# Score additions after the score products, and constants on fewer partitions, in a two-block transformer kernel

## The edit

The selector, the decay rows, their selector and the gates' bias rows are declared on 8, 36 or 40 partitions in place of 128, so that their matmuls contract over 8, 36 or 40. The clearing of the 128-partition row ahead of the head norm (one `memset` in each layer of the first block) goes. In the scores of a pair the product of queries and keys comes first and opens the PSUM group; the additions follow and the last of them closes it, and the wait for the position bias moves with them.

```diff
--- before.py
+++ after.py
@@ -229,8 +229,8 @@
         cond = sb("cond", [P, DC, COND + 32])
         ident = sb("ident", [P, P])
         ones = sb("ones", [P, P])
-        row_of_b = sb("row_of_b", [P, NH, P], F32R)
-        row_of = row_of_b.bitcast(F32)
+        row_of_b = sb("row_of_b", [BIAS_K, NH, P], F32R)
+        row_of = row_of_b[0:NH].bitcast(F32)
         causal = sb("causal", [P, TT, T], F32R)
         anti = sb("anti", [P, TT, T], F32R)
         ident_r = sb("ident_r", [P, P], F32R)
@@ -245,7 +245,7 @@
         mod_post = sb("mod_post", [P, 2, DC, 2])
         g_rows = sb("g_rows", [P, 4 * DEPTH, HD])
         gate_bias = sb("gate_bias", [4 * ML_H, 2 * DEPTH])
-        bias_parts = sb("bias_parts", [P, NT], F32R)
+        bias_parts = sb("bias_parts", [BIAS_K, NT], F32R)
         small = sb("small", [P, 200])
         att = sb("att", [P, 16])
         eps = sb("eps", [P, 1])
@@ -290,8 +290,8 @@
         expert_y_lo = rounded("expert_y_lo", 2048, 2, NT)
         expert_sel_t = rounded("expert_sel_t", 3328, 2 * P)
         ML_LO, ML_K = 32, 32 + ML_H
-        ml_both = rounded("ml_both", Y_AT, 2, 2 * T)
-        row_of_r = rounded("row_of_r", Y_AT + 4 * T, ML_H, P)
+        ml_both = rounded("ml_both", Y_AT, 2, 2 * T, parts=ML_K)
+        row_of_r = rounded("row_of_r", Y_AT + 4 * T, ML_H, P, parts=ML_K)
         ring = [view(at, UNIT) for at in [6400 + i * UNIT for i in range(6)] + [14848 + i * UNIT for i in range(2)]]
 
         def raw_of(seg, it, j):
@@ -672,7 +672,7 @@
                                       qk[:, part * BC:(part + 1) * BC, t * P:(t + 1) * P]) for t in range(TT) for part in range(2)])
             spread(heads_step, sb_units[6:8])
             fox = attend("soft", [dict(heads(v_fx, hh, pr, t),
-                                       add=[(row_of[:, 2 * pr + hh, :], rows[:, 3, 0:(t + 1) * P], None),
+                                       add=[(row_of[:, 2 * pr + hh, :], rows[0:NH, 3, 0:(t + 1) * P], None),
                                             (ident_r[:, :], causal[:, t, 0:(t + 1) * P], None)]) for hh, pr, t in order], ys=y_fx)
             gates_fx = []
             for dt in range(2):
@@ -880,7 +880,7 @@
             before = second_layer(l, before, ctx_turned[0])
 
 
-        rows_at, bias_at = view(PROB_AT, NH, P), view(PROB_AT + 1024, NT)
+        rows_at, bias_at = view(PROB_AT, NH, P)[0:BIAS_K], view(PROB_AT + 1024, NT)[0:BIAS_K]
         params = [(cols[:, :], a["cols"]), (ident[:, :], a["ident"])]
 
         later = [(x_tm[:, TT:2 * TT, :], a["ctx_2"][0].rearrange("(t p) d -> p t d", p=P)), (rows_at[0:NH], a["row_of"]), (rows_at[32:BIAS_K], a["row_of"]),
@@ -1890,8 +1890,6 @@
                     dve.wait_ge(half_saved[1], st.at["half1"])
                     if st.rope:
                         dve.wait_ge(pv_done, st.at["item"])
-                    if st.rows is not None:
-                        settled(nc.vector.memset(st.rows[:, 3, :], 0.0))
                 if 1 <= j <= t // TT:
 
                     pair = range(TT * (j - 1), TT * j)
@@ -2748,15 +2746,15 @@
                     adds = len(pair[0][0]["add"])
                     n_add = T if adds and nk > T else nk
                     pe.wait_ge(exp_done, k0 + i)
+                    for lo, hi in ([(0, nk)] if n_add == nk else [(0, n_add), (n_add, nk)]):
+                        for e, z in pair:
+                            ins = mm(z[:, lo:hi], e["q"], e["k"][:, lo:hi], start=lo == 0, stop=not adds)
                     for j in range(adds):
                         for e, z in pair:
                             lhs, rhs, ready = e["add"][j]
                             if ready is not None:
                                 pe.wait_ge(bias_ready, ready)
-                            mm(z[:, 0:n_add], lhs, rhs, start=j == 0, stop=False)
-                    for lo, hi in ([(0, nk)] if n_add == nk else [(0, n_add), (n_add, nk)]):
-                        for e, z in pair:
-                            ins = mm(z[:, lo:hi], e["q"], e["k"][:, lo:hi], start=lo == 0 and not adds, stop=hi == nk)
+                            ins = mm(z[:, 0:n_add], lhs, rhs, start=False, stop=j == adds - 1)
                     ins.then_inc(scores_done, 2)
 
                 def turn(i):
```

## The program it belongs to

```python
def forgetting_attention(q, k, v, log_f):
    cum_f = lax.cumsum(log_f, axis=log_f.ndim - 1)
    ...
        z = jnp.einsum('bhqd,bhkd->bhqk', qb, kb).astype(jnp.float32) * scale
        decay = cum_f[:, :, t0:kv_len, None] - cum_f[:, :, None, :kv_len]
        logits = jnp.where(k_pos <= q_pos, z + decay, -jnp.inf)
        p = jax.nn.softmax(logits, axis=-1)
...
def na_latent(q, k, v, kc, vc, rpb):
    ...
        s_win = jnp.einsum('bqhd,brqjhd->bhqrj', q_row, k_win).astype(jnp.float32) * scale + bias.astype(jnp.float32)
        s_ctx = jnp.einsum('bqhd,bshd->bhqs', q_row, kc).astype(jnp.float32) * scale
        p = jax.nn.softmax(jnp.concatenate([s_win..., s_ctx], axis=-1), axis=-1)
...
def mlstm_scan(q, k, v, ig, lf, state):
    ...
        logd = jnp.where(tril, b[..., :, None] - b[..., None, :] + igc[..., None, :], -jnp.inf)
...
    g_sb, g_fx = jnp.split(jax.nn.sigmoid(gate_pre + b_gate[l]), 2, axis=-1)
```

## Where the time went without the edit

| | before |
|---|---|
| median of 3 runs | 2794.92 us |
| the three runs | 2798.73, 2794.66, 2794.92 us |
| profiled execution, its time and its span | 2798.73 us, 2796.9 us |
| TensorE matmul busy | 2645.4 us (95%), 14804 instructions |
| VectorE busy | 1679.1 us (60%) |
| ScalarE busy | 1375.4 us (49%) |
| GpSimd busy | 93.3 us (3%) |
| mean granted TensorE clock | 0.981 |

### Profiler output for the unedited kernel

The page is one execution under the profiler, slowest core; times in us unless marked ns, Lnnn a source line. Parts: engine busy times, 40 slices in busy tenths (PEclk is TensorE's granted clock), DMA queues, the critical chain, the costliest instruction groups (busy, mean ns, idle before and its releaser), DMA issues.

```text
span 2796.9 us, 40664 instructions
## 1 busy us (share of the span) xinstructions
PE 2645.4 (95%) x14804; PEld 2149.8 (77%) x14804; DVE 1679.1 (60%) x2557; ACT 1375.4 (49%) x2245; POOL 93.3 (3%) x104
## 2 busy tenths in 40 slices
PE   8999999998999999899999999999999899989998
PEld 7768888676888888688876777777777678667997
DVE  5654445656998998354644545553454456455776
ACT  5544435554777776434335344432333544445654
POOL 2000001000000000000000100000000110010000
PEclk9999999999999999899999999999999899999999
DMA  7438795334999997322322213444552234334464
GB/s 225 134 122 265 246 304 160 125 121 166 316 333 323 322 325 266 98 68 68 87 82 58 68 57 102 148 147 136 151 161 74 83 113 121 90 99 127 141 185 143
DMA packets 352459, 444.88 MB, mean 159 GB/s; under 512 B 19616, under 2 KB 197920, under 8 KB 352288
## 3 DMA queue, kind: packets, MB, share of 16 engines
q1 hardware_dynamic: 349792, 435.44, 49.3%
q0 software_dynamic: 2208, 6.79, 0.8%
q10 hardware_dynamic: 288, 0.36, 0.0%
HBM read 441.48 MB, written 1.05 MB: 158 GB/s over the span
## 4 chain that ended last, share of the span: by engine, by line
PE 79%; DVE 8%; ACT 7%; issue 5%; DMA 1%; ACTq 0%; DVEq 0%
PE ps L2412 20%; PE ps L2440 15%; PE ps L2399 15%; PE ps L2453 7%; PE ps L2444 4%; ACT w_hi L1055 2%; PE ps L2461 2%; PE ps L2649 2%; PE ps L2770 2%; PE ps L2759 2%; PE ps L2477 1%; PE ps L2790 1%; DVE w_lo L1572 1%; PE ps L2756 1%; DVE att L2113 1%
## 5 line engine op out<-in xcount | busy, mean ns | idle before, releaser
L1572 DVE TENSOR_TENSOR w_lo<-raw,w_hi 128x1024 fp32r<-128x1024 f32 (+1 forms) x578 | 683.1, 1198 | 508.9 <-ACT w_hi L1055 445.2
L1055 ACT ACTIVATE w_hi<-raw 128x1024 fp32r<-128x1024 f32 (+1 forms) x578 | 585.7, 1030 | 251.8 <-PE ps L2412 119.2
L2440 PE MATMUL ps<-w_hi,h_hi 128*128 128x512 f32 (+1 forms) x992 | 403.3, 409 | 11.5 <-DVE h_lo L2025 3.9
L2440 PE MATMUL ps<-w_hi,h_lo 128*128 128x512 f32 (+1 forms) x992 | 380.1, 385 | 0.0
L2399 PE MATMUL ps<-h_hi,w_hi 128*128 128x256 f32 (+1 forms) x1008 | 301.4, 324 | 16.4 <-ACT w_hi L1055 11.3
L2453 PE MATMUL ps<-w_lo,h_hi 128*128 128x512 f32 (+1 forms) x992 | 298.2, 384 | 0.0
L2399 PE MATMUL ps<-h_lo,w_hi 128*128 128x256 f32 (+1 forms) x1008 | 296.7, 320 | 0.0
L2399 PEld LDWEIGHTS ps<-h_hi,w_hi 128*128 128x128 f32 x1008 | 192.2, 191 | 49.4 <-ACT w_hi L1055 15.3
L2440 PEld LDWEIGHTS ps<-w_hi,h_hi 128*128 128x128 f32 x992 | 188.5, 190 | 47.7 <-issue 11.2
L2453 PEld LDWEIGHTS ps<-w_lo,h_hi 128*128 128x128 f32 x992 | 183.3, 188 | 39.5
L2440 PEld LDWEIGHTS ps<-w_hi,h_lo 128*128 128x128 f32 x992 | 187.9, 189 | 29.2 <-issue 1.0
(11 more groups left out here) (303 smaller groups left out, 4219.3 us busy)
## 6 DMA issues: line engine op xcount, KB each, us to landing
raw<-in_w_in SPq DMA_DIRECT2D x196, 512.0 KB, 3.7
arena<-in_w_mod SPq DMA_DIRECT2D x96, 512.0 KB, 5.7
raw<-in_w_up SPq DMA_DIRECT2D x88, 512.0 KB, 4.6
raw<-in_w_gu_exp SPq DMA_DIRECT2D x64, 512.0 KB, 5.5
arena<-in_w_gu_exp SPq DMA_DIRECT2D x64, 512.0 KB, 4.9
arena<-in_w_gu_exp SPq DMA_DIRECT2D x64, 384.0 KB, 4.0
arena<-in_w_dn_exp SPq DMA_DIRECT2D x48, 512.0 KB, 6.2
raw<-in_w_gu_dense SPq DMA_DIRECT2D x44, 512.0 KB, 7.9
```

Source lines behind the costliest of these rows:

```text
L1055: nc.scalar.activation(w_hi[:, half, 0:n], place[:, 0:n], ACT.Copy).then_inc(seg.sig.hi_ready, 1)
L1572: nc.vector.tensor_tensor(w_lo[:, half, 0:n], place[:, 0:n], w_hi[:, half, 0:n].bitcast(F32), ALU.subtract).then_inc(seg.sig.lo_ready, 1)
L2440: ins = mm(ps[:, 2 * h + p % 2, 0:width], x[:, k + c, p * P:(p + 1) * P], wh[:, c * width:(c + 1) * width], start=opens and c == 0 and x i ...
```

## A guess before measuring

TensorE, busy for 2645.4 of 2796.9 us, was taken to bound the kernel. From 2794.92 us, 0.5 us for the selector and 0.2 us for the memsets were subtracted, giving about 2794.2 us, range 2790.5 to 2798.5.

## On the chip

Slower: a run takes 1.0% more time than it did.

The change makes the kernel slower: 2824.79 us against 2795.59 us (with a fourth run of the kernel before), a ratio of 1.0103 with a 95% interval of 1.0092 to 1.0115, or about 29 us. The profiled execution took 2821.74 us.

A forecast was written before the change was run, and what follows sets the result against it.

The forecast's parts named there:

- Half the partitions is worth at most 0.03 us per product, so the change gains about 0.5 us.: 64 selector products on TensorE, 8 partitions in place of 128: 2 us at 0.03 us each, about 0.5 us counted on.
- the way to the other side: Strongest slower case: switching 64-partition, 8-partition and full products drains about 0.35 us in each of 16 selector pairs; 2800.6 us; slower 0.07.
- The order inside a pair does not matter.: Score pairs where TensorE waits for exponentials: the wait precedes the whole pair before and after, so reordering gives nothing.
- the 25.9 us read for it: TensorE's wait for the exponentials ahead of score pairs, taken from the profile before as 25.9 us in 26 waits.
- The memsets are worth 0.2 us.: Two removed VectorE memsets of 0.27 us each: squares start at once, little reaches TensorE, perhaps 0.2 us gained.

## Looking back

### Why the prediction was wrong

The forecast was practically no change, 2794.2 us; the kernel took 2824.79 us against 2795.59 us, so the change cost 29 us, a ratio of 1.0103. The step that failed is the price of narrowing: it was put at a gain of 0.5 us for the selector and at nothing, without a reason, for the mLSTM's decay rows and the gates' bias rows. In its place the runs showed a loss of about 0.2 us at each switch between narrow and full products, 19.8 us for the mLSTM's tiles alone.

The main cause is the switching of TensorE between products over all partitions and products over few of them. The narrowed products stand one by one or in small groups among full ones, and at each switch the next weights are not loaded ahead: the record of their load starts together with its product, where in the kernel before it starts 0.23 us ahead. In the mLSTM's scores the narrow products alternate with the full mask products: an item (two decay products, two mask products and the score product) has four switches, which make it 0.77 us longer in the trace, and there are 24 items. Narrowing these two tiles alone, to 36 partitions, cost about 19.8 us of the 29. With the two narrow products of an item put side by side, two switches in place of four, the cost fell to about 9.5 us; with the tiles on 72 partitions, where the weights are loaded ahead as with 128, it was gone (2797.12 against 2796.6 us).

The Trainium skill says in "TensorEngine Tiling (Array Packing)", under "Key Properties", that a change of the tiling mode drains the engine; its list under "Available Configurations" has tilings with 64 rows each and with 32 rows each beside the untiled 128 rows. The runs agree: 36 partitions pay at each switch, 72 do not, and the price here is 0.77/4 = 0.19 us per switch.

- **"Half the partitions is worth at most 0.03 us per product, so the change gains about 0.5 us."** This step failed. It divided the time of a group of six additions and of four score products by their number, and took the number of partitions as a property of the single product. Its price is in the neighbours. The selector's records stayed as long (median 377 ns before, 373 ns after), and of two 36-partition products in a row only the first is longer (0.50 us, the second 0.39 us, as with 128 partitions).
- **The switch was named, as the way to the other side, and was mis-sized in its count.** A drain of 0.35 us was priced for the 16 score pairs of the forgetting attention, 16 x 0.35 = 5.6 us. In the trace such a pair is indeed 0.2 to 0.4 us longer (chain: 1.73 us before, 2.12 us after, for one of 256 columns). Left out were the 24 items of the mLSTM with four switches each and the 16 products of the gates' bias with a switch on the way in and, for most, on the way out, though the diff narrows their tiles too. The bias products show it directly in the trace after, where before they had no such idle time:

```profile
L2456 PE MATMUL ps<-bias_parts,row_of_b x16: 491/492/501, 110.4 to 616.8; 40*128 40x512 f32 x16
...
  issue: 5.8, 16
```

- **The profile before held the sign.** The weight loads of the score products on 64 partitions, which stand between products of other shapes, already carried idle time for which the profile shows no other engine; this is the view of their line in the kernel before (idle us, times):

```profile
L2759 PE MATMUL ps<-arena x384: 272/376/792, 49.6 to 2532.1; 64*128 64x256 f32 x128, 64*128 64x128 f32 x32, 64*128 64x512 f32 x32
...
  issue: 15.4, 39
```

  That is 0.39 us on average in 39 places, all of them weight loads. Counted over the switches that the diff adds, 96 in the mLSTM alone, it would have turned the forecast round. As a price it is too high: a switch that the diff added cost about 0.2 us.
- **"The order inside a pair does not matter."** Nearly: with the order alone changed the kernel took 2801.23 us against 2796.6 us, ratio 1.0012 with an interval of 1.0003 to 1.0022. It was argued from the waits alone, and the wait for the exponentials indeed only moved to the products that now come first (the 25.9 us read for it count the idle time of weight loads and of matmuls both; the matmuls alone waited 9.6 us in 7 places). A pair in the timeline is 0.20 us longer, which fits one more change of shape, from the additions to the product with the values on 128 x 64 weights; in 26 of 32 pairs that product follows at once, and its weights are not loaded ahead. That this is the whole reason is argued, not shown by a run.
- **"The memsets are worth 0.2 us."** Not told apart from the rest; at 0.27 us each and twice, they cannot weigh against 29 us.

The parts, each measured against the kernel before: mLSTM tiles 19.8 us, first block's tiles with the memsets removed 8.7 us, order 3.3 us, together 31.8 us. The whole change measured 29.2 us, which lies within what the intervals of the parts allow. How the 8.7 us divide between selector and gates' bias was not measured by a run; in the trace of the kernel with the first block's tiles alone, 14 of the 16 bias products account for 5.2 us.

### What to carry to other kernels

Rows of zeros in a contraction cost nothing here, while a lone narrow product among full ones costs two switches of about 0.2 us each (0.77 us for the four of an mLSTM item). Before trimming a matmul's partitions, look at what stands on either side of it: keep the shape of the neighbours, pad to it, or put the narrow products side by side. In a profile, look for idle time put down to "issue" ahead of the weight loads of a line whose tile shape differs from its neighbours', and count all the places that a shared declaration touches. Take the price from the starts of the products: here the idle time was 0.24 to 0.39 us where a switch cost 0.2 us.

### What the runs showed of the hardware that was not expected

A weight load for a product of the other shape is not recorded ahead of its product: with 128 or 72 partitions it starts 0.23 us ahead of it, with 36 partitions together with it (1225.41 and 1225.42). On the way out and on the return to the full shape the record at the switch is longer by the same 0.10 us, and of two products of 36 partitions in a row the second has its weights loaded 0.23 us ahead again. A change of the weights' columns does the same: behind full products, the load for the product with the values, on 128 x 64, starts with its product after 0.33 us of idle time. Between 36 and 72 partitions the cost of the mLSTM's tiles goes from 19.8 us to none. The selector's products on 8 partitions, the bias products on 40 and the score products on 64 show the late weight load too (idle 0.33 to 0.37 us on the way in or out); between 64 and 72 nothing was run.
